# Moving two of four weight sums per gate and up pair from VectorE to accumulating transfers issued by GpSimd

**Profiler page.** How to read it: one execution, slowest core, us unless ns; L and a number is a source line. 1 busy time by engine, 2 the same in 40 slices (tenths; PEclk the granted TensorE clock), 3 DMA queues, 4 the chain that set the end, 5 groups by cost and what they waited for, 6 DMA issues and landing times.

```text
span 1638.4 us, 23808 instructions
## 1 busy us (share of the span) xinstructions
PE 1601.1 (98%) x9444; PEld 1552.1 (95%) x9444; DVE 1046.5 (64%) x1620; ACT 662.5 (40%) x1068; POOL 81.1 (5%) x50
## 2 busy tenths in 40 slices
PE   6999899999999999999999999999999999999998
PEld 5999889989999999999999888798999999999998
DVE  5433665776776577477654666678767747756764
ACT  4532224553343244144332666555424414423431
POOL 3000100000000000000122122000000000000000
PEclk9999999999999999999999999999999999999999
DMA  4121002121222122212222211031222221221222
GB/s 139 52 65 53 26 27 65 53 77 52 78 78 78 52 78 79 77 52 71 80 70 79 66 44 39 12 91 52 65 80 63 84 71 52 71 84 52 78 77 78
DMA packets 197294, 108.12 MB, mean 66 GB/s; under 512 B 5536, under 2 KB 195104, under 8 KB 197184
## 3 DMA queue, kind: packets, MB, share of 16 engines
q1 hardware_dynamic: 195520, 104.61, 22.7%
q0 software_dynamic: 288, 1.57, 0.3%
q10 hardware_dynamic: 1376, 0.42, 0.1%
HBM read 99.51 MB, written 3.15 MB: 63 GB/s over the span
## 4 chain that ended last, share of the span: by engine, by line
PE 92%; DVE 4%; ACT 1%; issue 1%; DMA 1%; ACTq 0%; DVEq 0%
PE unit_ps L574 15%; PE unit_ps L576 14%; PE unit_ps L575 14%; PE unit_ps L876 13%; PE unit_ps L878 13%; PE unit_ps L877 13%; PE unit_ps L1043 2%; PE misc_ps L1010 1%; PE misc_ps L574 1%; PE misc_ps L576 1%; PE misc_ps L575 1%; PE unit_ps L769 1%; DMA w_raw<-in_ab_w_in 1%; DVE w_lo L1492 1%; DVE negmax L1980 1%
## 5 line engine op out<-in xcount | busy, mean ns | idle before, releaser
L876 PE MATMUL unit_ps<-h_pair,w_hi 128*128 128x384 f32 x1232 | 413.4, 336 | 6.1 <-ACT t L1351 3.7
L878 PE MATMUL unit_ps<-h_pair,w_lo 128*128 128x384 f32 x1232 | 412.2, 335 | 0.0
L877 PE MATMUL unit_ps<-h_pair,w_hi 128*128 128x384 f32 x1232 | 412.2, 335 | 0.0
L574 PE MATMUL unit_ps<-pair_b,w_hi 128*128 128x384 f32 x960 | 323.2, 337 | 6.5 <-DVE w_lo L1492 5.1
L576 PE MATMUL unit_ps<-pair_b,w_lo 128*128 128x384 f32 x960 | 321.3, 335 | 0.0
L575 PE MATMUL unit_ps<-pair_b,w_hi 128*128 128x384 f32 x960 | 321.3, 335 | 0.0
L876 PEld LDWEIGHTS unit_ps<-h_pair,w_hi 128*128 128x128 f32 x1232 | 231.3, 188 | 8.8 <-ACT t L1351 5.0
L877 PEld LDWEIGHTS unit_ps<-h_pair,w_hi 128*128 128x128 f32 x1232 | 231.3, 188 | 0.0
L878 PEld LDWEIGHTS unit_ps<-h_pair,w_lo 128*128 128x128 f32 x1232 | 231.3, 188 | 0.0
L574 PEld LDWEIGHTS unit_ps<-pair_b,w_hi 128*128 128x128 f32 x960 | 180.3, 188 | 8.8 <-DVE w_lo L1492 6.3
L1128 ACT ACTIVATE w_hi<-w_raw 128x1024 fp32r<-128x1024 f32 (+3 forms) x83 | 78.7, 948 | 257.8 <-PE unit_ps L576 194.1
(11 more groups left out here) (255 smaller groups left out, 2061.4 us busy)
## 6 DMA issues: line engine op xcount, KB each, us to landing
w_raw<-in_w_gate SPq DMA_DIRECT2D x22, 512.0 KB, 4.0
w_raw<-in_w_up SPq DMA_DIRECT2D x22, 512.0 KB, 5.2
w_raw_more<-in_w_gate SPq DMA_DIRECT2D x22, 512.0 KB, 4.0
w_raw_more<-in_w_up SPq DMA_DIRECT2D x22, 512.0 KB, 5.2
w_raw<-in_w_down SPq DMA_DIRECT2D x24, 384.0 KB, 3.6
w_raw_more<-in_w_down SPq DMA_DIRECT2D x24, 384.0 KB, 3.5
w_raw<-in_ab_w_in SPq DMA_DIRECT2D x16, 512.0 KB, 4.0
w_raw<-in_c_w_in SPq DMA_DIRECT2D x12, 512.0 KB, 3.8
```

The lines of the kernel that those rows point to most:

```text
L574: pe.matmul(out, w_hi, m_hi, start=start, stop=False)
L876: pe.matmul(out, hi, m_hi, start=starts and k == 0, stop=False, skip_group_check=True)
L877: pe.matmul(out, hi, m_lo, start=False, stop=False, skip_group_check=True)
L878: last = pe.matmul(out, lo, m_hi, start=False, stop=k == HK - 1, skip_group_check=True)
```

**Timings so far.**

| what | value |
|---|---|
| median of 3 runs | 1642.0 us |
| profiled execution: its own time / its span | 1640.27 us / 1638.4 us |
| mean granted TensorE clock in the profiled execution | 0.997 |
| PE (TensorE matmul) busy | 1601.1 us, 98%, 9444 matmuls |
| DVE (VectorE) busy | 1046.5 us, 64% |
| ACT (ScalarE) busy | 662.5 us, 40% |
| POOL (GpSimd) busy | 81.1 us, 5% |
| chain that ended last: PE / DVE / ACT / DMA | 92% / 4% / 1% / 1% |

**Computes.**

```python
def swiglu_ffn(x, norm_g, w_gate, w_up, w_down):
    h = rms_norm(x, norm_g)
    return x + (jax.nn.silu(h @ w_gate) * (h @ w_up)) @ w_down
```

**Change tried.** VectorE keeps the first two sums. The third (gate top += up top) and the fourth (wsum1 += gate bottom) become transfers between places in SBUF that add to what lies at the destination, 128 partitions x 512 float32 (256 KB) each, issued by GpSimd. ScalarE's split of the third sum waits for the first transfer's landing, that of the fourth sum for the second's. Two waits are added on VectorE.

```diff
+PAIR_AT = [BASE[f"gate_up{_l}{_c}"] + PRODUCTS * _i for _l in range(2) for _c, _t in enumerate(CHUNKS) for _i in range(_t)]
...
-                    act.wait_ge(sums_ready, 4 * q + {2: 2, 3: 3, 4: 1, 6: 4}[j])
+                    done, count = {2: (sums_ready, 2 * q + 2), 3: (tops_added, 16 * (q + 1)), 4: (sums_ready, 2 * q + 1),
+                                   6: (all_added, 16 * (q + 1))}[j]
+                    act.wait_ge(done, count)
...
                 if j == 1:
                     dve.wait_ge(weights_landed[up], 16 * turn)
+                    if q:
+                        dve.wait_ge(lo_split, PAIR_AT[q - 1] + PRODUCTS - KT)
                     dve.tensor_tensor(wsum[0][:, :, :], raws[up][:, 0:HK, :], raws[up][:, HK:, :], ALU.add).then_inc(sums_ready, 1)
-                    dve.wait_ge(sums_ready, 4 * q + 1)
+                    dve.wait_ge(sums_ready, 2 * q + 1)
                     dve.tensor_tensor(wsum[1][:, :, :], wsum[0][:, :, :], raws[gate][:, 0:HK, :], ALU.add).then_inc(sums_ready, 1)
-                elif j == 2:
-                    dve.wait_ge(sums_ready, 4 * q + 2)
-                    dve.tensor_tensor(raws[gate][:, 0:HK, :], raws[gate][:, 0:HK, :], raws[up][:, 0:HK, :], ALU.add).then_inc(
-                        sums_ready, 1)
-                elif j == 5:
-                    dve.wait_ge(sums_ready, 4 * q + 3)
-                    dve.wait_ge(lo_split, n - KT)
-                    dve.tensor_tensor(wsum[1][:, :, :], wsum[1][:, :, :], raws[gate][:, HK:, :], ALU.add).then_inc(sums_ready, 1)
...
                         ahead(n + 3)
+                        if q:
+                            dve.wait_ge(act_lo, q)
                         dve.wait_ge(p7_kept, q + 1)
...
+            def weight_sums(layer):
+
+                for q in range(FT * layer, FT * (layer + 1)):
+                    (gate, _), (up, _) = RAW_AT[PAIR_AT[q]]
+                    pool.wait_ge(sums_ready, 2 * q + 2)
+                    pool.wait_ge(lo_split, PAIR_AT[q] - KT + 1)
+                    pool.dma_start(raws[gate][:, 0:HK, :], raws[up][:, 0:HK, :], accum_op=ALU.add).then_inc(tops_added, 16)
+                    pool.wait_ge(lo_split, PAIR_AT[q] + 2 - KT + 1)
+                    pool.dma_start(wsum[1][:, :, :], raws[gate][:, HK:, :], accum_op=ALU.add).then_inc(all_added, 16)
+
+            weight_sums(0)
             squares(2, CHAIN["ffn0"])
...
+            weight_sums(1)
```

More of the change, by code:

```diff
@@ L399, in trunk_kernel @@
         h_squared = sem("h_squared")
-        sums_ready = sem("sums_ready")
+        sums_ready, tops_added, all_added = sem("sums_ready"), sem("tops_added"), sem("all_added")
         h_full, n_ready, hp_hi, hp_lo = sem("h_full"), sem("n_ready"), sem("hp_hi"), sem("hp_lo")
```

**Forecast.** TensorE, busy 98% of the span, was taken to bound the kernel. To 1642.0 us came 18 us of waits for the third sum, less perhaps 2 us from the freed VectorE: 1658 us, range 1639 to 1695.

**Effect.** Change in run time: +0.4%.

The changed kernel takes 1648.97 us (median of 7 runs, 1645.7 to 1652.21) against 1642.0 us. The ratio is 1.004, 95% interval 1.0026 to 1.0054: slower by 7 us. The profiled execution took 1645.7 us, its span 1643.9 us.

What follows compares the result with a forecast made beforehand.

Steps and rivals of the forecast that it cites:

- TensorE bounds the pairs: Pair products: TensorE is busy 98% of the span; a product of 12 matmuls takes about 2.1 us, a pair 14.6 us.
- the sums taken off VectorE lie in time TensorE does not wait for: VectorE's two removed sums, 0.69 us each, 61 us over 44 pairs: hardly any gain expected from removing them.
- The prediction had allowed 2 us for this: Whole kernel: the freed VectorE gives back perhaps 2 us, set against 18 us of waits.
- The slack of 3.5 us between release and landing: Third sum's transfer, released at the second sum's end: may take 2.1 + 1.4 = 3.5 us before TensorE stands still.
- The 4 us for the transfer: Third sum's transfer: estimated 4 us, with two operands read, GpSimd's issue and weight loads in flight; a 256 KB load takes 2.9.
- 0.5 us over the slack in each of 36 pairs, 18 us: About 36 of 44 pairs directly follow another; each pays 0.5 us waiting for the third sum, 18 us in all.
- an adding transfer is longer than a plain one: Transfers within the pairs: an accumulating transfer reads two operands, one reason for estimating 4 us.
- One landing time for all pairs: Third sum's transfer: a single estimate of 4 us, applied to all of about 36 directly following pairs.
- the fourth sum's transfer has time to spare: Fourth sum in each pair: it moves ahead and has several microseconds to spare.

**Why the prediction was right in kind and wrong in size.**

The main cause: the third sum's transfer reaches ScalarE 3.6 us after VectorE releases it (0.3 us until GpSimd starts, 3.3 us to landing), where VectorE's own sum was there after 2.1 us, and ScalarE's eviction of the next pair's first product stands behind the split of that sum. That pair's third product waits for the eviction. TensorE's waits ahead of third products grew from 4.8 to 12.5 us. With that eviction moved ahead of the split, and both transfers left in, the kernel took 1638.7 us instead of 1649.0 us.

- That TensorE bounds the pairs, and that the sums taken off VectorE lie in time TensorE does not wait for: right. VectorE's busy time fell by 54.5 us, and TensorE's waits outside the third products by only 1.4 us. With the eviction moved ahead of the split, 3.2 us were gained on the kernel before, 2.9 us of it in the first chunks of the two layers. The prediction had allowed 2 us for this.
- The slack of 3.5 us between release and landing, worked out from when the eviction ended and when the third product began: right. One pair followed in the trace used 3.64 us and waited 0.11 us.
- The 4 us for the transfer, 0.5 us over the slack in each of 36 pairs, 18 us: this is the step that failed. The mechanism was right and the term was set too long: the transfer took 3.6 us from release to landing (0.3 and 3.3 us in the median). All 36 pairs did wait, but most of them 0.1 us; the 44 third products waited 7.7 us longer in all, not 18. Near the edge of a slack, an error of 0.4 us in a duration is a factor of five in the wait: 0.5 against 0.1 us.
- That an adding transfer is longer than a plain one: right, and measured. The same 256 KB as a plain copy by GpSimd landed in 2.3 us, and the kernel with the copy, which leaves the third sum out, took 1640.0 us: no loss.
- One landing time for all pairs: wrong. Most took 3.2 to 3.4 us, but some took up to 4.1 us, and 11 pairs of 36 with waits of 0.2 to 1.0 us bring 6.4 of the 9.0 us that directly following third products waited after the change.
- That the fourth sum's transfer has time to spare: right. With the third sum alone back on VectorE the kernel took 1641.7 us, as before the change. What the prediction did not see is that this move also protects the kernel: with the third sum as a transfer and the fourth left on VectorE it took 1674.7 us. The two halves of the change do not add up: the third alone costs 33 us, the fourth alone nothing, both together 7 us.

How exactly the third's lateness, with the fourth sum on VectorE, is handed from pair to pair is not shown by a run. There, moving the one eviction ahead left the time at 1672.6 us and shifted the wait to another eviction, which stood behind the fourth sum's split; a plain copy in place of the adding transfer left 1653.4 us. The trace with the eviction moved shows VectorE idle for 2.57 us ahead of its own split of the third sum, with the fourth sum behind that in its order.

**What to carry to other kernels.**

Before handing a small operation to a transfer, find what stands behind its consumer in that engine's program order: the wait blocks that work too, and its deadline counts, not the operand's own. Compare release plus landing with that deadline pair by pair, and expect the late tail, not only the median, to make much of the cost. Where the deadline is missed, move the work that doesn't need the data ahead of the wait: here one split moved behind an eviction turned 7 us lost into 3 us gained. Look at every engine that waits for the data: with the fourth sum left on VectorE the same move changed the time only from 1674.7 to 1672.6 us, and VectorE's own wait had stayed.

**What the runs showed of the hardware.**

An adding transfer of 256 KB within SBUF, issued by GpSimd, occupied GpSimd for 0.86 us and landed in 3.3 us; the plain copy occupied it for 0.56 us and landed in 2.3 us. It used 144 packets where the copy used 80 (12960 packets less 288 over 88 transfers, and 64 fewer in each copy). The Trainium skill, "Collectives: The Full Stack", the section on the bandwidth ceiling, says of the add in a collective (ReduceScatter) that it is slower because it needs two source reads, not because of the adding. The packet counts here, 144 against 80, fit that. The Trainium skill, "DMA: Bandwidth & Descriptors", the section on the anatomy of a GpSimd transfer, gives 2.0 us plus the bytes over 436 GB/s; that would be 2.6 us here, an estimate. The copy came in under it and the adding transfer 0.7 us over, and the measurements decide.

The late landings often coincide with instruction loads. The queues and issues of the changed kernel from 1260 to 1265 us (packets, MB, share of 16 engines; then KB and us to landing) show a packet of the instruction queue q8 beside a transfer that landed in 4.0 us:

```profile
q1 hardware_dynamic: 1437, 0.72, 53.8%
q0 software_dynamic: 141, 0.26, 30.8%
q8 instruction: 1, 0.02, 1.4%
...
w_raw_more<-w_raw_more POOLq DMA_DIRECT2D x1, 256.0 KB, 4.0
```

Over 44 pairs each of the changed kernel, the one with the eviction first and the one with the fourth sum on VectorE, 16 of the 21 third-sum transfers with such a packet in the 3.6 us behind their issue landed in 3.6 us or more, and 13 of the 111 without. That is a coincidence in time; no run took the instruction loads away. Weight loads beside the transfer go with late landings too, but less: of the 111, 10 of the 51 with 200 or more packets of the load queue (q1) in that stretch were late, and 3 of the 60 with fewer.
